# A decoder layer on eight cores: small matmuls placed around the projection, shared pool buffers, respaced conversions, squares summed on VectorE

## What was changed

- Followers that use a PSUM bank (head-sum and pool matmuls) are marked `"bank"`. In the paired stretch the counters go down before the projection group; then at most one such follower is emitted ahead of the group and at most one behind it. The head-sum matmul comes three steps after its group everywhere (before: two in the paired stretch).
- `pooled` (2 buffers) and `us` (2 buffers) become four buffers that hold a pool result, and then its scaled product, until that is stored.
- The five conversions among blocks 4 to 6 move into attention: twelve at steps 2 to 112, every ten, then 132, 196, 202, 208, 214, 220 (before: every fourteen from 4 to 130, then 206, 222, 238).
- The first 12 weight tiles and the first residual load, all at step 161 before, are emitted at 162 to 178.
- The squares of the residual are written as float32 to two buffers, and VectorE adds them up; the norm of a block then takes one matmul with the matrix of ones instead of eight.

```diff
@@ -168,7 +168,7 @@
     P.add("G", **k)
     if what in ("q", "k"):
         pend.append([1, lambda: square_qk(P, k)])
-        pend.append([2 if P.n.get("pairs") else 3, lambda: finish_qk(P, k)])
+        pend.append([3, lambda: finish_qk(P, k), "bank"])
     elif what == "v" and e == 3:
         vb = vs_buffer(b)
         P.bump("vst%d" % vb, 16)
@@ -183,13 +183,13 @@
-            pend.append([next(at), lambda g=g: pool_mix(P, b, g)])
+            pend.append([next(at), lambda g=g: pool_mix(P, b, g), "bank"])
         pend.append([next(at), lambda: window_a(P, b, 1, uses)])
         for o in range(4):
             pend.append([next(at), lambda o=o: window_b(P, b, 1, o)])
         for g in range(2, 4):
             pend.append([next(at), lambda g=g: pool_out(P, b, g)])
-            pend.append([next(at), lambda g=g: pool_mix(P, b, g)])
+            pend.append([next(at), lambda g=g: pool_mix(P, b, g), "bank"])
 
 
@@ -226,7 +226,7 @@
 def pool_mix(P, b, g):
     bank, use = P.bank()
     i = P.bump("u_mm")
-    P.bump("ust%d" % (i % 2), 16)
+    P.bump("ust%d" % (i % 4), 16)
     P.add("UM", b=b, g=g, i=i, bank=bank, use=use)
 
@@ -234,13 +234,23 @@
 
     for d in pend:
         d[0] -= 1
-    while True:
-        due = [d for d in pend if d[0] <= 0]
-        if not due:
-            return
-        d = due[0]
-        pend.remove(d)
-        d[1]()
+    while run_due(pend, None):
+        pass
+
+
+def run_due(pend, small):
+
+    due = [d for d in pend if d[0] <= 0]
+    if not due:
+        return False
+    d = due[0]
+    if small is not None and len(d) == 3:
+        if not small[0]:
+            return False
+        small[0] -= 1
+    pend.remove(d)
+    d[1]()
+    return True
 
 
@@ -378,11 +388,18 @@
             P.bump("sc")
             P.bump("p_mul")
             P.add("S", c=c, i=i, H=H, s=s, p=p, blocks=blocks, j=j, hh=hh, bank=bank, use=use)
+        for d in pend:
+            d[0] -= 1
+        small = [1]
+        while run_due(pend, small):
+            pass
         while fill and fill[0][0] <= idx + 1:
             fill.pop(0)[1]()
         if idx in conv_at:
             convert(P)
-        tick(pend)
+        small = [1]
+        while run_due(pend, small):
+            pass
         for i in ((idx - 2, idx - 1) if idx >= 2 else ()):
             H, s = i // 24, i % 24
...
@@ -468,16 +480,18 @@
     if what == "n":
         bank, use = P.bank()
         P.bump("c_on")
+        P.bump("c_add", 6)
+        P.bump("c_ac")
         P.bump("c_rs")
         P.bump("c_nm", 8)
-        P.add("CN", B=B, bank=bank, use=use)
+        P.add("CN", B=B, bank=bank, use=use, ct_free=TILE_AT[("u", B - 1, 31, 0)] + 1 if B else 0)
         return
     w = TILE_AT[it]
     P.bump("wc")
     if what == "o":
         bank, use = P.bank()
         P.bump("c_sq")
-        P.add("CO", B=B, m=m, wt=w, bank=bank, use=use, ct_free=TILE_AT[("u", B - 1, 31, 0)] + 1 if B else 0)
+        P.add("CO", B=B, m=m, wt=w, bank=bank, use=use)
     elif what == "u":
         bank, use = P.bank()
@@ -526,8 +540,6 @@
             t()
             if tab and i % 2 == 1:
                 tab.pop(0)()
-            if (b, i) in ((4, 8), (5, 2), (5, 10), (6, 2), (6, 10)):
-                convert(P)
             if b == 7 and i == 14:
                 assert not tab
                 for ld in [x for x in loads if x[0] == 0]:
@@ -539,8 +551,10 @@
 
     def early():
         P.add("EARLY", mm=P.total["mm"], x_on=P.total["x_on"])
-        first_weights(P)
-        load_resid(P, 0)
+
+    def some_weights():
+        for _ in range(NW // 4):
+            load_weight(P)
 
     def joined():
         P.join(PROJ_SEMS)
@@ -554,9 +568,9 @@
     items = [lambda it=it: mlp_item(P, it) for it in ITEMS]
     cut = ITEMS.index(("u", 3, 20, 0))
     fill = spread(proj[6:], 0, 166)
-    fill += [(160, kv_end), (161, early), (190, joined)] + spread(items[:cut], 194, 386)
+    fill += [(160, kv_end), (161, early), (162, some_weights), (166, some_weights), (170, lambda: load_resid(P, 0)), (174, some_weights), (178, some_weights), (190, joined)] + spread(items[:cut], 194, 386)
     fill.sort(key=lambda x: x[0])
-    attention(P, pend, loads, fill, tuple(range(4, 144, 14)) + (206, 222, 238))
+    attention(P, pend, loads, fill, tuple(range(2, 122, 10)) + (132, 196, 202, 208, 214, 220))
     P.banks += [2, 3]
     for t in items[cut:]:
@@ -651,8 +665,7 @@
     l1 = A.take(4224, F32).rearrange("p (g r c) -> p g r c", g=2, r=4)
     l1f = l1.rearrange("p g r c -> p g (r c)")
     l2 = A.take(4224, F32).rearrange("p (g r c) -> p g r c", g=2, r=4)
-    pooled = [A.take(1024) for _ in range(2)]
-    us = [A.take(1024) for _ in range(2)]
+    pooled = [A.take(1024) for _ in range(4)]
 
     C_END = A.at
@@ -797,7 +813,7 @@
                 ew.wait_ge(S["u_pool"], k["i"] + 1)
                 if k["use"]:
                     ew.wait_ge(S["mb%d" % k["bank"]], k["use"])
-                e.matmul(bank(k["bank"]), lhsT=poolwv[:, k["g"], :], rhs=pooled[k["i"] % 2], start=True, stop=True).then_inc(S["u_mm"], 1)
+                e.matmul(bank(k["bank"]), lhsT=poolwv[:, k["g"], :], rhs=pooled[k["i"] % 4], start=True, stop=True).then_inc(S["u_mm"], 1)
             elif kind == "TF":
                 ew.wait_ge(S["ld_act"], 144)
@@ -878,10 +894,8 @@
             elif kind == "CN":
                 if k["use"]:
                     ew.wait_ge(S["mb%d" % k["bank"]], k["use"])
-                for j in range(8):
-                    ew.wait_ge(S["c_sq"], 8 * k["B"] + j + 1)
-                    t = e.matmul(bank(k["bank"]), lhsT=onesm[:], rhs=cT[:, j, :], start=j == 0, stop=j == 7)
-                t.then_inc(S["c_on"], 1)
+                ew.wait_ge(S["c_ac"], k["B"] + 1)
+                e.matmul(bank(k["bank"]), lhsT=onesm[:], rhs=accb, start=True, stop=True).then_inc(S["c_on"], 1)
             elif kind == "CU":
                 ew.wait_ge(S["wr%d" % (k["wt"] % NW)], 16 * (k["wt"] // NW + 1))
@@ -951,9 +965,7 @@
             elif kind == "UM":
                 i = k["i"]
                 ew.wait_ge(S["u_mm"], i + 1)
-                if i >= 2:
-                    ew.wait_ge(S["ust%d" % (i % 2)], 16 * (i // 2))
-                e.activation(out=us[i % 2], in_=bank(k["bank"]), func=AF.Copy, scale=pscale[:, k["g"]:k["g"] + 1]).then_inc(S["mb%d" % k["bank"]], 1)
+                e.activation(out=pooled[i % 4], in_=bank(k["bank"]), func=AF.Copy, scale=pscale[:, k["g"]:k["g"] + 1]).then_inc(S["mb%d" % k["bank"]], 1)
             elif kind == "TM":
                 pw, hg = k["pw"], k["hg"]
@@ -991,9 +1003,12 @@
                 e.activation(out=v, in_=v, func=AF.Exp, scale=-1.0).then_inc(S["o_ex"], 1)
             elif kind == "CO":
                 ew.wait_ge(S["mb%d" % k["bank"]], k["use"] + 1)
-                if k["ct_free"]:
-                    ew.wait_ge(S["wc"], k["ct_free"])
-                e.activation(out=cT[:, k["m"], :], in_=hT[k["B"] % 2][:, k["m"], :], func=AF.Square).then_inc(S["c_sq"], 1)
+                B, m = k["B"], k["m"]
+                if m == 1 and B:
+                    ew.wait_ge(S["c_ac"], B)
+                elif m > 1 or B:
+                    ew.wait_ge(S["c_add"], 6 * B + (0 if m == 0 else max(1, m - 2)))
+                e.activation(out=sqc[k["m"] % 2], in_=hT[k["B"] % 2][:, k["m"], :], func=AF.Square).then_inc(S["c_sq"], 1)
             elif kind == "CN":
                 ew.wait_ge(S["c_on"], k["B"] + 1)
@@ -1006,6 +1021,22 @@
                 if k["u"] >= 2:
                     ew.wait_ge(S["ff"], k["u"] - 1)
                 e.activation(out=rl[k["u"] % 2], in_=bank(k["bank"]), func=AF.Relu).then_inc(S["mb%d" % k["bank"]], 1)
+
+    def add_square(e, ew, B, m):
+
+        ew.wait_ge(S["c_sq"], 8 * B + m + 1)
+        if m == 1:
+            if B:
+                ew.wait_ge(S["c_ac"], B)
+            e.tensor_tensor(out=acc, in0=sqc[0], in1=sqc[1], op=ALU.add).then_inc(S["c_add"], 1)
+            return
+        ew.wait_ge(S["c_add"], 6 * B + m - 1)
+        if m < 7:
+            e.tensor_tensor(out=acc, in0=acc, in1=sqc[m % 2], op=ALU.add).then_inc(S["c_add"], 1)
+            return
+        if B:
+            ew.wait_ge(S["c_on"], B)
+        e.tensor_tensor(out=accb, in0=acc, in1=sqc[1], op=ALU.add).then_inc(S["c_ac"], 1)
 
     def dve(e):
@@ -1105,11 +1136,11 @@
             elif kind == "UP":
                 i, g, b = k["i"], k["g"], k["b"]
                 src = (l1[:, 0], l2[:, 1], l1[:, 0], l2[:, 1])[g]
-                dst = r4(pooled[i % 2])
+                dst = r4(pooled[i % 4])
                 ew.wait_ge(S["w_b"], k["w_b"])
                 ew.wait_ge(S["w_a"], k["w_a"])
-                if i >= 2:
-                    ew.wait_ge(S["u_mm"], i - 1)
+                if i >= 4:
+                    ew.wait_ge(S["ust%d" % (i % 4)], 16 * (i // 4))
                 t = e.scalar_tensor_tensor(out=dst, in0=src[:, :, 4:132], scalar=1.0 / POOLW[g], in1=ub[:, g, :, 4:132],
```

(17 more changed lines are left out.)

## The program it belongs to

```python
def reference(x, mix_norm_g, w_in, pool_w, pool_scale, q_norm_g, k_norm_g, rel_bias,
              w_out, mlp_norm_g, w_up, w_down):      # x: (4, 8192, 1024) float32
    h = x
    a = rms_norm(h, mix_norm_g)
    proj = einsum('bsd,de->bse', a, w_in)            # [u_pool | q | k | v], 512 each
    # channels 0..511: trailing means over 2/4/8/16 tokens minus the token,
    # then a 128x128 map per group and a scale per channel
    y_pool = multiscale_pool_mixer(u_pool, pool_w, pool_scale)
    # channels 512..1023: 8 heads of 64, QK-norm, relative bias; three patterns
    # (window, dilation) = (128,1), (512,4), (2048,16), merged by softmax denominators
    y_attn = dilated_attention_mixer(q, k, v, q_norm_g, k_norm_g, rel_bias)
    h = h + einsum('bse,ed->bsd', concatenate([y_pool, y_attn]), w_out)
    c = rms_norm(h, mlp_norm_g)
    ff = square(relu(einsum('bsd,df->bsf', c, w_up)))     # 4096 wide
    return h + einsum('bsf,fd->bsd', ff, w_down)
```

## Baseline

| what | value |
|---|---|
| time, median of 3 runs | 1746.52 us (1740.03 to 1796.98) |
| the profiled execution's own time | 1734.64 us |
| its span, slowest core | 1733.1 us |
| spans of the eight cores | 1717.5 to 1733.1 us |
| mean granted TensorE clock of the cores | 0.961 to 0.968 |
| TensorE matmul busy | 1577.5 us (91%) |
| VectorE busy | 785.2 us (45%) |
| ScalarE busy | 683.5 us (39%) |
| GpSimd busy | 224.0 us (13%) |

### Profiler output for the unedited kernel

The page is one execution under the profiler, slowest core; times in us unless marked ns, Lnnn a source line. Parts: engine busy times, 40 slices in busy tenths (PEclk is TensorE's granted clock), DMA queues, the critical chain, the costliest instruction groups (busy, mean ns, idle before and its releaser), DMA issues.

```text
span 1733.1 us, 31822 instructions; the slowest of 8 cores (1717.5 to 1733.1 us)
## 1 busy us (share of the span) xinstructions
PE 1577.5 (91%) x10312; PEld 809.0 (47%) x10312; DVE 785.2 (45%) x1241; ACT 683.5 (39%) x1181; POOL 224.0 (13%) x194
## 2 busy tenths in 40 slices
PE   4998995777777769999999999999999999999999
PEld 1443443444454535555555555544444444444444
DVE  2476664666666645435534453452331331331330
ACT  3657764564656535433533443341131131221220
POOL 2333353333322210010010010010000000000000
PEclk8999998899899889999999999999999999999999
DMA  8899857565665677696574674555665665655553
GB/s 183 185 191 158 149 146 180 120 159 107 135 116 156 207 165 203 196 255 188 166 253 152 204 234 147 193 174 174 210 194 177 219 178 176 220 177 176 171 158 121
DMA packets 167837, 306.56 MB, mean 177 GB/s; under 512 B 36608, under 2 KB 74624, under 8 KB 164800
## 3 DMA queue, kind: packets, MB, share of 16 engines
q1 hardware_dynamic: 161104, 272.61, 52.0%
q0 software_dynamic: 5280, 31.61, 12.9%
q10 hardware_dynamic: 1296, 0.31, 0.1%
HBM read 290.93 MB, written 64.01 MB: 205 GB/s over the span
## 4 chain that ended last, share of the span: by engine, by line
PE 79%; DMA 7%; DVE 4%; issue 4%; ACT 4%; SPq 1%; POOL 1%; ACTq 0%; DVEq 0%; POOLq 0%
PE ps L900 25%; PE ps L891 25%; PE ps L788 11%; PE ps L876 6%; DMA mixs<-arena 5%; PE ps L826 4%; ACT arena L977 2%; DVE arena L1141 1%; PE ps L855 1%; DVE arena L1080 1%; DMA arena<-xT 1%; PE ps L761 1%; DMA arena<-mixs 1%; PE ps L867 1%; PE ps L864 1%
## 5 line engine op out<-in xcount | busy, mean ns | idle before, releaser
L900 PE MATMUL ps<-arena 128*128 128x512 bf16 x2048 | 457.5, 379 | 0.0
L891 PE MATMUL ps<-arena 128*128 128x512 bf16 x2048 | 452.4, 380 | 0.0
L788 PE MATMUL ps<-arena 128*128 128x512 bf16 (+1 forms) x1280 | 307.8, 391 | 8.9 <-DVE arena L1028 4.2
L900 PEld LDWEIGHTS ps<-arena 128*128 128x128 bf16 x2048 | 199.0, 98 | 233.4
L891 PEld LDWEIGHTS ps<-arena 128*128 128x128 bf16 x2048 | 199.1, 98 | 232.6 <-issue 2.7
L1168 DVE TENSOR_TENSOR arena<-arena 128x512 bf16<-128x512 f32 x256 | 178.7, 699 | 254.3 <-ACT arena L1008 253.7
L1008 ACT ACTIVATE arena<-ps 128x512 f32<-128x512 f32 x256 | 153.0, 597 | 348.3 <-PE ps L891 345.7
L1141 DVE TENSOR_TENSOR arena<-arena 128x512 bf16<-128x512 bf16 x384 | 203.3, 545 | 188.6 <-ACT arena L977 173.1
L977 ACT ACTIVATE arena<-ps 128x512 bf16<-128x512 f32 x384 | 207.2, 591 | 127.5 <-PE ps L826 119.9
L788 PEld LDWEIGHTS ps<-arena 128*128 128x128 bf16 x1280 | 125.1, 102 | 154.8 <-issue 32.4
L826 PE MATMUL ps<-arena 128*128 128x128 bf16 x1536 | 134.1, 231 | 26.0 <-ACT arena L977 17.2
(11 more groups left out here) (69 smaller groups left out, 958.3 us busy)
## 6 DMA issues: line engine op xcount, KB each, us to landing
arena<-wup_bf SPq DMA_DIRECT2D x256, 256.0 KB, 3.1
arena<-wdn_bf SPq DMA_DIRECT2D x256, 256.0 KB, 2.9
arena<-wo_bf SPq DMA_DIRECT2D x64, 256.0 KB, 3.2
arena<-xT SPq DMA_DIRECT2D x8, 2048.0 KB, 8.9
out<-arena SPq DMA_DIRECT2D x64, 256.0 KB, 2.1
arena<-vsc SPq DMA_DIRECT2D x72, 192.0 KB, 5.1
arena<-vsc SPq DMA_DIRECT2D x16, 768.0 KB, 6.6
arena<-xT POOLq DMA_DIRECT2D x22, 512.0 KB, 10.8
```

The lines of the kernel that those rows point to most:

```text
L788: t = e.matmul(o, lhsT=lhsT, rhs=rhs, start=kt == 0, stop=kt == 7)
L891: t = e.matmul(bank(k["bank"]), lhsT=wring[k["wt"] % NW][:, j, :], rhs=cT[:, j, :], start=j == 0, stop=j == 7)
L900: t = e.matmul(bank(k["bank"]), lhsT=wring[k["wt"] % NW][:, j, :], rhs=ffT[:, 8 * q + j, :], start=q + j == 0, stop=q == 3 and j == 7)
```

## Measured

New time over old: 0.9869, so faster.

The changed kernel took 1719.76 us (median, 1717.38 to 1723.78) beside 1743.97 us for the kernel before. The ratio is 0.9869, 95% interval 0.9834 to 0.9903: 1.3% faster, some 23 us of the forecast 36.

A forecast was written before the change was run, and what follows sets the result against it. TensorE was taken to set the pace nearly everywhere, with waits before 700 us; -9 (squares), -18 (small matmuls) and -9 (buffers, conversions) sum to -36 us on 1746.5, giving 1710 us, range 1688 to 1738.

The forecast's parts named there:

- the small matmuls: Small matmuls beside the projection: a third step of delay and one on either side of the group, counted at -18 us.
- the buffers and the conversions taken out of the projection: Before 345 us: four buffers remove a 12.7 us pool-matmul wait, five conversions less ease its transfers; -9 us.
- the squares: Residual's sum of squares in eight blocks: one matmul instead of eight saves 12 us, 3 us back beside attention; net -9.
- the conversions put into attention: Three more conversions in the attention stretch, counted at nothing.
- two waits of 36 us together: 345 to 760 us: head-sum matmul waits 17.6 us for ScalarE's square, pool matmul 18.8 us for VectorE's eviction.
- The 12: Residual's squares in eight blocks: 56 fewer matmuls at 0.216 us save 12 us, nearly all on the path.
- The 3: Blocks sharing time with attention: the one matmul waits for a VectorE addition queued behind attention's work, 3 us back.

## Review

### Why the prediction was right about the direction and over a third of its gain did not come

The forecast was 1710 us (1688 to 1738), 36 us less: 18 for the small matmuls, 9 for the buffers and the conversions taken out of the projection, 9 for the squares, nothing for the conversions put into attention. 1719.8 was measured, some 23 us less. That the time lies in the range is in part luck, since the terms missed in both directions: the paired stretch gave more than forecast, the squares nothing, and a burst of conversions that the sum doesn't have cost 16.

**The main cause of the gain is the paired stretch**, where projection and attention share TensorE. From the first score matmul to the first output-projection matmul it shrank from 350.7 to 317.0 us (medians of the cores). Two parts of the change did it:

- *The placing of the small matmuls.* The forecast took two waits of 36 us together, the head-sum matmul's for ScalarE's square and the pool matmul's for VectorE's eviction, and counted half, 18. With the placing alone put back this stretch grows by 24.5 us and the kernel takes 1734.1 us, 14 more. The larger part is the head-sum's wait: 19.0 us in this stretch before, none after, 19.3 with the placing undone. The pool matmul's wait fell from 26.0 to 14.5 us (24.6 undone), but, as the forecast had said of a part, it turned into another: the projection groups' wait for the same eviction rose from 5.2 to 13.8. What the sum had not is the clock: on core 0 the same 2600 matmuls took 251.9 us at a granted clock of 0.87 before and 242.4 us at 0.90 after.
- *The four pool buffers.* The forecast counted 9 us for them and the moved conversions. With two buffers for the pool result and two for the product the kernel takes 1731.8 us (one execution), 12 more, by one wait: on its slowest core ScalarE stands 14.9 us for a store, and TensorE 14.4 behind it. Before, this wait was 12.7 us on the slowest core and 7.1 to 10.8 on the others. The size was about right and one of its two reasons wrong: the forecast put the wait into the projection ahead of attention, where five conversions less would ease the transfers. It is in the paired stretch, which starts at 263 us and not near 345, and into which the change moves conversions.

**Where a third of the gain went: the burst of conversions.** Here the forecast failed. It priced the moved conversions at nothing and looked for their harm in the first half of attention. With the last six at steps 122, 132, 142, 206, 222 and 238 instead of 132, 196, 202, 208, 214 and 220 the kernel takes 1703.2 us, 16.6 less, and the stretch from the first MLP matmul to the last score matmul 498.9 us instead of 514.9. The plan's positions are 6 steps apart, yet GpSimd issued five conversions within 2.51 us at 583.8 us. Once the projection is over, its only other work is the last multiplication of each attention output; it waits for that until 582.6 us, and then nothing holds it. The DMA engines were then full, at 118 GB/s; SyncE's queue stood 15.2 us at the residual's load, and TensorE waited 11.9 us for a weight tile, in 20 us with a granted clock of 0.74. Two at once, in the respaced run, let the same load pass in 0.43 us. The diff held what is needed to see the burst, though not its price: GpSimd's step for a conversion has no wait, and it has no other step from the conversion at 196 to the one at 220. The Trainium skill says in "Trainium Architecture — The Big Picture", What this means for kernel authors, that the engines are independent processors that only semaphores tie together; the trace agrees, five issues within 2.51 us. The Trainium skill's "DMA: Bandwidth & Descriptors", Queues, rings and completion order, has each DMA engine take packets from its queues in turn; that would fit a load that slows while another queue is full, but no run here shows the turns themselves.

**The squares gave nothing.** The forecast was 56 matmuls at 0.216 us, 12 us, less 3 for the queue on VectorE. The 12 fit what the trace shows: with the eight matmuls put back the four blocks where the MLP runs alone take 6.1 us more (534.3 against 528.2). The 3 were mis-sized: they were 10.0 us of waits in the changed kernel, four of up to 3.2 us, since the last addition stands on VectorE behind attention's multiplications, which wait for ScalarE in turn. With the eight matmuls back the kernel takes 1718.3 us against 1719.8, and with the tail respaced as well 1701.5 against 1703.2; both differences lie inside the intervals.

**The early part.** The first score matmul comes 6.6 us earlier. With all conversions where they were before, it comes at 267.9 us instead of 256.1, and the paired stretch is 7 us shorter. The larger part of the delay is one stall on six of the eight cores: SyncE's queue takes 15 to 18 us to issue two stores, VectorE stands 8 to 12 us for a store behind them, and TensorE 7 to 12 us for VectorE; on the two cores without it the first score comes at 258 us. Net, taking five conversions out of the projection is worth some 5 us (1708.6 us against 1703.2 with the tail respaced; the intervals of these two overlap, and the start of the output projection, 578.5 against 572.3 us, carries the reading).

**What stays open.** The stretch from the first MLP matmul to the last score matmul grew from 487.8 to 514.9 us. Of these 27 us the burst is 16.0 (to 498.9) and the squares 5.4 (to 493.5); the last 5.7 are not explained. A wait of the output projection for the mixed rows is part of them: from 650 us on it is 2.1 to 5.5 us with the burst gone and eight matmuls, where it was at most 2.1 before, and 0.3 to 2.7 with the placing undone. The outputs of attention are now emitted ahead of the MLP's steps instead of behind them, so the load may wait for a store more; that is argued, not tried. Nor was the later emission of the first weight tiles undone, or the head-sum's third step of delay tried without the limit on small matmuls. After one such wait of 5.33 us in the changed kernel (core 5) the trace shows matmuls 0.43 us apart, the lower clock level of 1.2 GHz, where 0.216 is the usual. The Trainium skill's "TensorE: Matmul & The Clock Gate", Wait — 56ns, not 53.3ns?, has 426.7 ns from start to start for a 512-column matmul on a cold array; the trace agrees:

```profile
859.49 3.57 PE L892 MATMUL ps<-arena 128*128 128x512 bf16 x8 [5.33 <-DMA arena<-mixs]
859.87 0.15 PEld L892 LDWEIGHTS ps<-arena 128*128 128x128 bf16 x1 [0.27 <-issue]
860.29 0.15 PEld L892 LDWEIGHTS ps<-arena 128*128 128x128 bf16 x1 [0.28 <-issue]
860.72 0.15 PEld L892 LDWEIGHTS ps<-arena 128*128 128x128 bf16 x1 [0.27 <-issue]
```

### What to carry to other kernels

Where a step has no wait, its place in a plan is no time: ask what the engine that issues it does in between, and count how many such steps fall behind its last wait, since five transfers at once cost 16 us that two did not. Where few PSUM banks rotate, give a small user of a bank time until its input is there, and put a large group between two small users, so that the eviction runs beside it; together that was worth 24.5 us of 341.5 in the paired stretch, most of it the wait for the input. Moving sums from TensorE to VectorE pays where TensorE alone is the limit (1.5 us for each block here) and is lost where the result stands on VectorE behind other work.

### What the hardware showed that was not expected

Five conversions of 1 MB written each were issued within 2.51 us (core 0). In the 20 us from the first issue the DMA engines had a busy share of 1.02 and moved 147 GB/s, in the next 20 us 0.99 and 114 GB/s. With two at once it was 0.85 and 179 GB/s, then 0.63 and 211 GB/s, so the busier engines moved less; what else was in flight isn't the same in the two. The issue of one 2 MB load took 15.21 us instead of 0.43 in SyncE's queue meanwhile, so a queue can be held by the traffic of another one, with no semaphore between them. And the same 2600 matmuls took 9.5 us less once their idle gaps had shrunk, at a granted clock of 0.90 instead of 0.87.
